# Retention of the sample group by loaded queries and by row groups, with one state load and the last pieces of the mixing section in another order

**Trace summary.** The page is one execution under the profiler, slowest core; times in us unless marked ns, Lnnn a source line. Parts: engine busy times, 40 slices in busy tenths (PEclk is TensorE's granted clock), DMA queues, the critical chain, the costliest instruction groups (busy, mean ns, idle before and its releaser), DMA issues.

```text
span 1539.3 us, 28725 instructions
## 1 busy us (share of the span) xinstructions
PE 1515.3 (98%) x11881; PEld 1431.3 (93%) x11881; DVE 839.6 (55%) x944; ACT 660.6 (43%) x687; POOL 144.0 (9%) x269
## 2 busy tenths in 40 slices
PE   9999999999999999999999999999999999999998
PEld 7999999998777999999999999999987689999998
DVE  4655545456337665554465554554663466655543
ACT  5444346434216454443264444453341354544432
POOL 1000000233322000000000000013332210000000
PEclk9999999999989999999999999999999899999999
DMA  7555454686966545554555544548878636555452
GB/s 265 165 164 166 159 170 149 219 278 220 292 205 221 185 144 164 163 163 158 171 160 164 165 159 153 183 151 245 267 247 272 201 109 192 165 163 163 157 164 94
DMA packets 240913, 284.67 MB, mean 185 GB/s; under 512 B 8080, under 2 KB 223440, under 8 KB 240816
## 3 DMA queue, kind: packets, MB, share of 16 engines
q1 hardware_dynamic: 219120, 212.48, 43.5%
q0 software_dynamic: 21216, 69.49, 13.8%
q10 hardware_dynamic: 480, 1.33, 0.2%
HBM read 275.01 MB, written 8.26 MB: 184 GB/s over the span
## 4 chain that ended last, share of the span: by engine, by line
PE 89%; ACT 4%; DVE 3%; DMA 2%; issue 1%; ACTq 0%; POOLq 0%; POOL 0%; DVEq 0%
PE ps L743 25%; PE ps L745 24%; PE ps L744 24%; PE ps L899 4%; PE ps L909 2%; PE ps L982 2%; ACT w_hi L488 1%; PE ps L1036 1%; DVE w_lo L1244 1%; PE ps L1020 1%; DMA attn_s<-in_state_ret 1%; PE ps L889 1%; DMA kv<-in_cache_v 1%; ACT prob_p L643 0%; DMA kv<-in_cache_k 0%
## 5 line engine op out<-in xcount | busy, mean ns | idle before, releaser
L743 PE MATMUL ps<-h_hi,w_hi 128*128 128x288 f32 x2112 | 639.8, 303 | 2.9 <-DVE w_lo L1244 2.0
L744 PE MATMUL ps<-h_hi,w_lo 128*128 128x288 f32 x2112 | 625.6, 296 | 0.0
L745 PE MATMUL ps<-h_lo,w_hi 128*128 128x288 f32 x2112 | 623.9, 295 | 0.0
L1244 DVE TENSOR_TENSOR w_lo<-raw,w_hi 128x2048 fp32r<-128x2048 f32 (+2 forms) x204 | 441.8, 2166 | 278.8 <-ACT w_hi L488 278.7
L488 ACT ACTIVATE w_hi<-raw 128x2048 fp32r<-128x2048 f32 (+2 forms) x204 | 370.0, 1814 | 384.0 <-PE ps L745 381.6
L743 PEld LDWEIGHTS ps<-h_hi,w_hi 128*128 128x128 f32 x2112 | 398.5, 189 | 26.9 <-issue 19.2
L744 PEld LDWEIGHTS ps<-h_hi,w_lo 128*128 128x128 f32 x2112 | 399.6, 189 | 0.7
L745 PEld LDWEIGHTS ps<-h_lo,w_hi 128*128 128x128 f32 x2112 | 400.2, 189 | 0.0
L745 PE MATMUL ps<-arena,w_hi 128*128 128x288 f32 x704 | 208.6, 296 | 0.0
L743 PE MATMUL ps<-arena,w_hi 128*128 128x288 f32 x704 | 208.3, 296 | 0.0
L744 PE MATMUL ps<-arena,w_lo 128*128 128x288 f32 x704 | 205.5, 292 | 0.0
(11 more groups left out here) (200 smaller groups left out, 1400.7 us busy)
## 6 DMA issues: line engine op xcount, KB each, us to landing
raw<-in_w_ffn SPq DMA_DIRECT2D x104, 1024.0 KB, 5.3
raw<-in_w_in SPq DMA_DIRECT2D x44, 1024.0 KB, 6.6
kv<-in_cache_k POOLq DMA_DIRECT2D x128, 256.0 KB, 3.9
kv<-in_cache_v POOLq DMA_DIRECT2D x128, 256.0 KB, 4.3
raw<-in_w_ffn SPq DMA_DIRECT2D x32, 896.0 KB, 4.8
raw<-in_w_o SPq DMA_DIRECT2D x8, 1024.0 KB, 5.7
attn_s<-in_state_ret SPq DMA_DIRECT2D x8, 512.0 KB, 9.9
out<-attn_s SPq DMA_DIRECT2D x8, 512.0 KB, 3.5
```

The costliest lines, as they stand in the source:

```text
L743: pe.matmul(out, w, x, start=start, stop=False)
L744: pe.matmul(out, wl, x, start=False, stop=False)
L745: return pe.matmul(out, w, xl, start=False, stop=stop)
L1244: dve.tensor_tensor(w_lo[:, at, 0:n], raw[:, at, 0:n], w_hi[:, k % 2, 0:n].bitcast(F32), ALU.subtract)\
```

**Starting point.**

- measured time: 1542.71 us, median of 3 (1532.87 to 1543.72)
- profiled execution, its own time: 1541.01 us
- its span: 1539.3 us
- TensorE busy: 1515.3 us (98%)
- VectorE, ScalarE, GpSimd busy: 55%, 43%, 9%
- TensorE's mean granted clock: 0.988 of full
- chain that ended last: PE 89%, ACT 4%, DVE 3%, DMA 2%
- state load, 512 KB, issue to landing: 9.9 us (median of 8)
- weight slab of the projection, 1 MB: 6.6 us (median of 44)

**Computes.**

```python
def retention_chunk(state, q, k, v):
    ...
    inner = jnp.einsum('bihd,bjhd->bhij', q, k) * dmat[None]
    o = jnp.einsum('bhij,bjhe->bihe', inner, v)
    o = o + jnp.einsum('bihd,bhde->bihe', q, state) * jnp.exp(lg[None, :] * (i[:, None] + 1.0))[None, :, :, None]
    k_dec = k * jnp.exp(lg[None, :] * (C - 1.0 - i[:, None]))[None, :, :, None]
    new_state = jnp.exp(lg * C)[None, :, None, None] * state + jnp.einsum('bjhd,bjhe->bhde', k_dec, v)
    return new_state, o
```

**Change tried.** The sample's decayed queries of a head (128 x 32) become the loaded weights, and the states stream past them: four matmuls, each with the states of two sequences (256 columns), write to four groups of 32 output partitions in one bank. ScalarE copies this to SBUF, and two matmuls with a 0/1 constant ("pick") take out the right block of each sequence and turn it. For the new states the sample rows of keys and values stand four times, on partitions 0, 32, 64 and 96; each group of 32 rows makes two sequences' outer products (256 columns), in the order 0, 2, 1, 3, with the prompt's two matmuls and a wait in the middle, so that two row groups do not write to one bank at once. The four copies come from float32 matmuls with the identity instead of one transpose. The value mask is made once for all heads. The load of state 1 is issued behind slab 18, and the second group's prompt probabilities, outputs and value transposes come one quarter later.

```diff
--- before.py
+++ after.py
@@ -78,7 +78,7 @@
 
 
 C_SHAPES = (("ident", 128), ("ones", 128), ("heads", 128), ("causal", 384), ("pastb", P), ("pageb", N_PAGES), ("newb", 2 * TS),
-            ("decay", H_R * SEQ), ("kdecay", 3 * H_R), ("qdecay", H_R * TS), ("batch", DEC_BATCH),
+            ("decay", H_R * SEQ), ("kdecay", 3 * H_R), ("qdecay", H_R * TS), ("batch", 2), ("pick", 2 * TS),
             ("rank", 4), ("sdecay", H_R * TS))
 C_AT, _at = {}, 0
 for _name, _n in C_SHAPES:
@@ -132,7 +132,10 @@
         c["qdecay"][:, hh * TS:(hh + 1) * TS] = np.exp(lg * (i % 4 + 1.0))[None, :]
         ok = (r[:, None] // 4 == i[None, :] // 4) & (i[None, :] % 4 >= r[:, None] % 4)
         c["sdecay"][:, hh * TS:(hh + 1) * TS] = np.where(ok, np.exp(lg * np.maximum(i[None, :] % 4 - r[:, None] % 4, 0)), 0) * ks
-    c["batch"][:] = (r[:, None] // 4) == np.arange(DEC_BATCH)[None, :]
+    c["batch"][:] = (r[:, None] % TS) // 4 == 2 * (r[:, None] // TS) + np.arange(2)[None, :]
+    for n in range(2):
+        t = np.arange(TS)[None, :]
+        c["pick"][:, n * TS:(n + 1) * TS] = (r[:, None] % TS == t) & (t // 4 == 2 * (r[:, None] // TS) + n)
     c["rank"][:] = np.arange(1, 5)[None, :]
     return np.concatenate([c[n] for n, _ in C_SHAPES], axis=1).astype(np.float32)
 
@@ -221,6 +224,7 @@
         o_sample = pair_flat[:, 4 * T + 512:4 * T + 1024]
         inner = [pair_flat[:, n * 448:n * 448 + 384] for n in range(2)]
         inner_s = [pair_flat[0:TS, n * 448 + 384:n * 448 + 416] for n in range(2)]
+        read_s = pair_flat[:, 896:1152]
         q_dec = [pair_flat[:, n * 448 + 416:n * 448 + 448] for n in range(2)]
         S = attn_s[:, :].rearrange("p (g k) -> p g k", g=2)
         state = attn_s[:, 0:2048].rearrange("p (a b e) -> p a b e", a=2, b=8)
@@ -228,7 +232,7 @@
 
         probT = wk[:, 0:2048].rearrange("p (g n r) -> p g n r", g=2, n=N_PAGES)
         probT_new = wk[0:TS, 2048:2304].rearrange("p (g r) -> p g r", g=2)
-        v_masked = wk[0:TS, 2304:3328].rearrange("p (b e) -> p b e", b=8)
+        v_masked = wk[:, 2304:3328].rearrange("p (h n e) -> p h n e", h=H_R, n=2)
         probT_p = wk[:, 2304:3840].rearrange("p (h k) -> p h k", h=4)
 
         prob_p = [over(f"prob_p{n}", [P, 4, 384], F32, (ZQR * chunk, TOK * chunk + 6144)[n]) for n in range(2)]
@@ -277,9 +281,12 @@
         state_stored = [signal(f"state_stored{s}", 2, 0, 16) for s in range(2)]
         state_p_stored = signal("state_p_stored", 1, 0, 16)
         inner_done = signal("inner_done", H_R)
+        ret_even = signal("ret_even", 2 * H_R)
+        ret_read = signal("ret_read", H_R)
+        ret_read_out = signal("ret_read_out", H_R)
         ret_in = signal("ret_in", H_R)
         ret_o = signal("ret_o", H_R)
-        ret_masked = signal("ret_masked", H_R)
+        ret_masked = signal("ret_masked")
         ret_o_read = signal("ret_o_read", H_R)
         ret_out = signal("ret_out", H_R)
         ret_act = signal("ret_act", H_R)
@@ -384,8 +391,8 @@
 
                 sp.wait_ge(sm_tr.sem, sm_tr.after(layer, 2))
                 load_state(0)
+                z_slab(18)
                 load_state(1)
-                z_slab(18)
                 store_state(0)
                 next_state(2)
                 z_slab(19)
@@ -585,10 +592,10 @@
                     act.wait_ge(kv_used.sem, kv_used.after(layer, 2 * u + half + 1))
                     act.activation(kT[:, u % 2, 2 * half, :], ps[:, 4, :], ACT.Copy).then_inc(kt_act.sem, 1)
 
-                def token_rows(n, tr, tok):
+                def token_rows(rows, tr, tok):
                     act.wait_ge(tr_done.sem, tr_done.after(layer, tr))
                     act.activation(tok[:, 0:2, :], ps[:, 2:4, :], ACT.Copy)
-                    act.activation(tok[0:TS, 2, :], ps[0:TS, 7, :], ACT.Copy).then_inc(tok_act.sem, 1)
+                    act.activation(tok[0:rows, 2, :], ps[0:rows, 7, :], ACT.Copy).then_inc(tok_act.sem, 1)
 
                 def sample_exp(g):
                     act.wait_ge(sm_bias.sem, sm_bias.after(layer, g + 1))
@@ -613,6 +620,10 @@
                                               src, ACT.Copy)
                     last.then_inc(pv_out.sem, 1)
 
+                def ret_state_read(h):
+                    act.wait_ge(ret_read.sem, ret_read.after(layer, h + 1))
+                    act.activation(read_s, ps[:, 3, 0:2 * P], ACT.Copy).then_inc(ret_read_out.sem, 1)
+
                 def ret_output(h):
                     act.wait_ge(ret_o.sem, ret_o.after(layer, h + 1))
                     act.activation(orT[:, h, :], ps[:, 3, 0:T], ACT.Copy).then_inc(ret_o_read.sem, 1)
@@ -627,13 +638,13 @@
                         hi_slab(ZIN + 6 + u // 2)
                     k_transposed(u, 1)
                     if u == 3:
-                        token_rows(0, 1, k_tok)
+                        token_rows(TS, 1, k_tok)
                     if u == 5:
-                        token_rows(1, 2, v_tok)
+                        token_rows(TS, 2, v_tok)
                     if u == 11:
                         sample_exp(0)
                     if u == 14:
-                        token_rows(2, 4, vr_tok)
+                        token_rows(P, 4, vr_tok)
 
                 def prompt_exp(hb):
                     act.wait_ge(pp_max.sem, pp_max.after(layer, hb + 1))
@@ -665,14 +676,18 @@
                 act.activation(z[:, ZGR:ZGR + 4, :], z[:, ZGR:ZGR + 4, :], ACT.Silu).then_inc(gr_silu.sem, 1)
                 hi_slab(ZIN + 16)
                 act.wait_ge(kv_stored.sem, kv_stored.after(layer, 4))
+                ret_state_read(0)
                 ret_output(0)
                 ret_state_p(0)
+                ret_state_read(1)
                 ret_output(1)
                 hi_slab(ZIN + 17)
                 ret_state_p(1)
+                ret_state_read(2)
                 ret_output(2)
                 hi_slab(ZIN + 18)
                 ret_state_p(2)
+                ret_state_read(3)
                 ret_output(3)
                 ret_state_p(3)
                 hi_slab(ZIN + 19)
@@ -882,11 +897,15 @@
                         last = pe.matmul(ps[:, 4 + c, 0:T], heads, qk_squares[:, 4 * n + c, :], start=True, stop=True)
                     last.then_inc(qk_sum.sem, 1)
 
-                def token_major(zc):
+                def token_major(zc, copies):
                     for c in range(4):
-                        for t in range(3):
-                            rows = P if t < 2 else TS
-                            last = pe.transpose(ps[0:rows, (2, 3, 7)[t], c * P:(c + 1) * P], z[:, zc + c, t * P:t * P + rows], ident)
+                        for t in range(2):
+                            pe.transpose(ps[:, 2 + t, c * P:(c + 1) * P], z[:, zc + c, t * P:(t + 1) * P], ident)
+                        if copies == 1:
+                            last = pe.transpose(ps[0:TS, 7, c * P:(c + 1) * P], z[:, zc + c, SEQ:T], ident)
+                        else:
+                            for j in range(copies):
+                                last = pe.matmul(ps[j * TS:(j + 1) * TS, 7, c * P:(c + 1) * P], z[:, zc + c, SEQ:T], ident, start=True, stop=True)
                     last.then_inc(tr_done.sem, 1)
 
                 def transposes(u, half):
@@ -939,19 +958,19 @@
                         last.then_inc(new_scores.sem, 1)
                     if u == 3:
                         pe.wait_ge(new_read.sem, new_read.after(layer, 1))
-                        token_major(ZK)
+                        token_major(ZK, 1)
                     if u == 5:
                         pe.wait_ge(z_done.sem, z_done.after(layer, evicted(6)))
                         pe.wait_ge(tok_act.sem, tok_act.after(layer, 1))
-                        token_major(ZV)
+                        token_major(ZV, 1)
                     if u == 10:
                         pe.wait_ge(z_done.sem, z_done.after(layer, evicted(10)))
                         pe.wait_ge(tok_act.sem, tok_act.after(layer, 2))
-                        token_major(ZKR)
+                        token_major(ZKR, 4)
                     if u == 14:
                         pe.wait_ge(z_done.sem, z_done.after(layer, evicted(12)))
                         pe.wait_ge(tok_dve.sem, tok_dve.after(layer, 1))
-                        token_major(ZVR)
+                        token_major(ZVR, 4)
 
                 def transpose_probs(g):
                     pe.wait_ge(sm_norm.sem, sm_norm.after(layer, g + 1))
@@ -1004,36 +1023,50 @@
                     pe.matmul(ps[:, 2, 256:384], kr[:, P:SEQ], qr[:, P:SEQ], start=True, stop=True)
                     pe.matmul(ps[0:TS, 2, 384:384 + TS], kr[:, SEQ:T], qr[:, SEQ:T], start=True, stop=True).then_inc(inner_done.sem, 1)
 
-                def ret_outputs(h):
+                def ret_state_read(h):
 
                     pe.wait_ge(ret_in.sem, ret_in.after(layer, h + 1))
                     if h:
                         pe.wait_ge(ret_o_read.sem, ret_o_read.after(layer, h))
```

(55 more changed lines are left out.)

**Forecast.** TensorE, busy for 98% of the span, was taken to bound the kernel. Terms of -6.5 - 5.5 + 2.5 - 2.5 = -12 us gave 1531 us; with 2 to 3 us from the clock, 1528 us, range 1516 to 1539.

**Outcome.** The kernel now needs 1.0% less time.

In the comparison for the result the changed kernel took 1524.49 us (median of 9, 1517.83 to 1531.66) and the kernel before 1539.07 us (median of 9, 1532.87 to 1543.72). The ratio is 0.9896, with a 95% interval of 0.9869 to 0.9924: the change takes 14.6 us off.

What follows compares the result with a forecast made beforehand.

Steps and rivals of the forecast that it cites:

- Reads: State reads of one head, 1.8 us, become four 256-column matmuls, about 0.5, plus picks, 0.45: 6.5 us saved for eight.
- Outer products in row groups: State outer products, 1.9 us a head, run in paired row groups at about 1.1: 5.5 us saved in all.
- Four-fold copies: Sample-row copies in two transposes of each layer take two passes instead of one, about 0.15 us each of 16: 2.5 us lost.
- Order of the last pieces: Second group's probability transposes moved behind a quarter of weights remove most of TensorE's 2.8 us wait: 2.5 us saved.
- Clock: Leaner passes in the stretch with half-clock spells may shorten one: 2 to 3 us more saved on average, uncertain both ways.
- State 1 too late: State 1, needed near 412 us, lands late behind the 1 MB slab; TensorE waits, falls to half clock: near 1552 us.

**Why the prediction was right in its total and wrong in its parts.**

The main cause of the gain is the granted clock. Before the change the sample's states were read with passes of four moving columns, eight matmuls or sixteen passes to a head, and after four of the eight reads in the profiled execution TensorE fell to the half clock, busy all the while. Four traces hold such reads, 32 in all, and each of the 16 spells of their mixing sections begins within 1.6 us behind the start of a read's last pass (4 spells in the kernel before, 4 with the new states alone, 7 with the orders alone, 1 with the old passes put beside the new reads). The four traces without such reads have no spell in the mixing section. With the reads done as four matmuls of 256 columns the mean clock over repeated executions rises from 0.989 to 0.997, and that change alone took the kernel from 1539.4 to 1522.0 us. That it is the clock and not the shorter reads is shown by the old reads with the same sixteen passes, streaming 128 columns instead of four: they take as long as before at the full clock (14.8 us to 14.6), and the kernel still fell from 1540.7 to 1527.1 us, with a mean clock of 0.997. These passes also stream another tile and write anew where the old ones add. But with four-column passes that write anew, put beside the new reads, the mean clock fell from 0.997 to 0.992, so the few columns matter without the adding too.

The forecast was 1528 us, range 1516 to 1539, that is 14.7 us off the 1542.7 us then known, and 1524.5 us was measured, 14.6 us below the 1539.1 us of the kernel before. The sum was 12 us of work and 2 to 3 us of clock. Measured, it is about 4 us of work and 11 us of clock: time times mean clock, an estimate of the time with no spell, fell from 1522.3 to 1518.4 us, and the rest of the 14.6 us is what the clock gave back. The total came out by luck, because two errors of some 8 us cancelled. Point by point, with times from the traces in which a microsecond at the half clock is counted as half:

- **Reads: 6.5 us forecast, 5.6 measured** (14.6 us before; 5.1 for the reads and 3.9 for the picks after). The mechanism was right: a pass of four columns costs 0.11 us like one of 128, and column groups run side by side. The four matmuls of 256 columns cost 0.64 us a head and not 0.5.
- **Outer products in row groups: 5.5 us forecast, 4.1 measured** (19.3 to 15.2 us with the prompt's two matmuls among them). The sum put 1.9 us a head against 1.1 and booked 0.7 of the 0.8 between them. Two groups of 32 rows do overlap: a head's eight passes of 256 columns take 1.27 us, in two pairs of groups of 0.64 us each, where four passes of 512 took 1.91. But one pass of 512 columns is 0.43 us, and two of 256 in a row should be no more, so by this estimate about 0.2 us of each pair goes into the change to row groups and back, and the prompt's matmuls in the middle became 0.9 us longer in all. The Trainium skill, "TensorE: Matmul & The Clock Gate", section "Measured speedup vs the span model", gives 3.07 times for four row groups with 512 columns. Here pairs of 256 columns were run, with full-array passes between them, and the whole block gained 19.3/15.2 = 1.27 times.
- **Four-fold copies: 2.5 us lost by forecast, 6.1 measured.** This term was sized worst. Each of the 16 groups of four copies takes 0.36 us where the transpose took 0.11 (5.7 us in all), and the 64 full transposes beside them slowed too, from 7.4 to 9.6 us. With the row groups and their copies alone the kernel took 1540.6 us, 1.0032 times the one before (1.0001 to 1.0063): no gain and perhaps a small loss, not the gain of 3 us that the sum gave them.
- **Order of the last pieces: 2.5 us forecast; 2.6 us measured at the full clock with both orders alone.** The wait for the normalised probabilities, 2.8 us before, is gone after. The times of that kernel alone leave it unclear, 0.9972 times the one before (0.9936 to 1.0007), and in a kernel with the new reads and states the orders moved the end by 0.4 us only.
- **Clock: 2 to 3 us forecast, about 11 measured. This is the step that failed.** The spells were seen, with a clock of 0.50 at 435 to 440 us, and leaner passes were named as what may shorten one. What was not done is to add the spells up: in the trace of before they come to 31 us in the mixing section, half of which, 15 us, is lost. Nor was it asked what TensorE did ahead of each. The answer was in the same trace.
- **State 1 too late, with its load queued behind a slab of 1 MB, near 1552 us by forecast: did not happen.** In the first layer it was read about 1 us after its load had landed, 11.6 us behind its issue. TensorE waited for a state once, for 0.6 us, and that was the second layer's first one. The margin is thin.

TensorE counts as busy through every spell, so the busy share gave no hint. The Trainium skill, "TensorE: Matmul & The Clock Gate", section "Part 1: The HAM clock gate (the "warmup" mystery)", says that the clock follows how busy the engine has been lately, and that the default is the throttled level. The traces here agree that recent activity sets it, but activity is not the busy time of the profile: sixteen passes of four columns fill 1.8 us of it and are followed by a fall, and sixteen of 128 columns in the same time are not. The Trainium skill, "TensorE: Matmul & The Clock Gate", section "HAM oscillation — how this bites in real kernels", names idle gaps of TensorE as what brings the level down. Here the falls came without them: 14 of the 16 spells follow 5 us in which TensorE had no idle time, and waits of 0.7 to 1.4 us elsewhere brought no fall.

Three things stay open. With the old passes put beside the new reads the mean clock was 0.992, better than the 0.989 of before, and nothing here tells why. The reads alone took 1522.0 us and the whole change 1524.5 us, in separate comparisons, so the rest of the change is not shown to be worth keeping. And of the changed kernel only an execution with no spell was profiled, so where the spells stand in those with a mean clock of 0.993 or 0.994 is not known. One kind of spell has nothing to do with the reads: at 13 to 20 us, in the start of the program, it stands in the traces of five of the eight kernels, with the old reads and without them, and takes 3.4 us; it was not looked into.

**What to carry to other kernels.**

Before costing a change to small matmuls, list the stretches at the half clock, add up half of their length, and look at what TensorE did just ahead of each. Matmuls with very few moving columns and new weights for each are doubly dear: a pass of four took as long here as one of 128 columns (0.11 us), and a row of them can bring the clock down for what follows; load the small operand and stream the large one. Packing into row groups needs its operands on other partitions, and making those copies cost more here (6.1 us) than the packing gave back (4.1 us): price both on the same sheet.

**What the runs showed of the hardware that was not expected.**

- Sixteen passes of four columns over 1.8 us were followed, in 16 of 32 cases, by spells of 3.4 to 17 us at the half clock, mostly with no idle time in front; as many passes of 128 columns in the same time were not (mean clock 0.988 and 0.997).
- The same kernel's executions differ by its spells: the mean clock of the kernel before went from 0.976 to 0.999 over 35 executions and its time from 1525.5 to 1557.2 us, while time times clock stayed between 1519.3 and 1524.7 us.
- Two row groups of 32 rows that write to different banks overlap: 0.64 us for four passes of 256 columns, two in each group, against 0.43 us for a single pass of 512.
